# Halo tokens gathered on 16 rows, bf16 copies of w_up and w_out made during the mixer, and four buffers for the history rows

## The edit

- The hidden columns of the two halo tokens of each block are gathered (`hH`, 16 columns), and the q projection, its norm and its transposes, the z projection, the query norm of the DeltaNet and the output norm with its gate are done once, at block 29, on 16 rows. The DeltaNet's two output columns of a halo block are computed at that block and kept (`OT`), and its queries too (`YH`). The q convolution of a pair whose first block is no owned one starts at column 254 and not at 128.
- w_up and w_out are copied to bf16 tensors in HBM (`wupd`, `woutd`) by 23 DMAs of POOL's queue, held back by the norms of blocks 4 to 15; w_up and w_out are then loaded from these. The 11 copies of w_down follow the norms of blocks 16 to 26 and no longer 8 to 28.
- The history rows use four buffers (`fout`) and four semaphores in place of one, and each piece of them waits for its own chunks of the last group and not for the last chunk of all.
- `ORDER` is new for all five engines.

```diff
         assert next(stream, name) == name, name
 
 
+HB = 29
+
+
 def is_qo(b):
-    return b % 4 != 0
+    return is_own(b) or b == HB
+
+
+def is_halo(b):
+    return b % 4 == 1
 
 
 def is_own(b):
@@ -226,10 +233,11 @@
 
 
 def qo_index(b):
-    return 3 * (b // 4) + b % 4 if b >= 0 else 0
+    return 0 if b < 0 else 2 * (b // 4) + b % 2 + (1 if b < HB else 2) if is_own(b) else 2 * NQ - 1
 
 
 QO = [-1] + [b for b in range(NB) if is_qo(b)]
+RH = slice(0, 2 * NQ)
 UNITS = [(Q, hg, kb) for Q in range(NQ) for hg in range(2) for kb in range(4 * Q + 3, -1, -1)]
 NU = len(UNITS)
 SUNITS = [(s, G) for s in range(NSEQ) for G in range(NPG // 4 - 1, -1, -1)]
...
@@ -324,6 +332,8 @@
     krec = dscr("krec", [NB, 2, 128, 768], BF16)
     spod = dscr("spod", [128, 1024], BF16)
     wdnd = dscr("wdnd", [DFF, D], BF16)
+    wupd = dscr("wupd", [11, 128, DC, 512], BF16)
+    woutd = dscr("woutd", [128, DC, D], BF16)
     browd = dscr("browd", [3, 1024], BF16)
     x1d = dscr("x1d", [(NOUT + 1) * 128, D])
 
...
@@ -473,6 +483,9 @@
     skp, skt = SK[:, 0:2048], SK[:, 2048:4096].rearrange("p (a t) -> p a t", a=16)
     hO = sb(m0, "hO", [128, 128], F32)
     hoT = sb(m0, "hoT", [128, 4, 2 * NQ], F32)
+    hH = sb(m0, "hH", [128, DC, 2 * NQ], BF16)
+    YH = sb(m0, "YH", [128, 4, 2 * NQ], BF16)
+    OT = hoT
     hsm = sb(m0, "hsm", [128, 8], F32)
     ssp, satt = sb(m0, "ssp", [128, 256], BF16), sb(m0, "satt", [128, 256], BF16)
     sR = ring(m0, 2, "sR", [128, 64], BF16)
@@ -521,6 +534,7 @@
     FHo = AR[:, 5632:5808].bitcast(F32).rearrange("p (c t) -> p c t", c=44)
     XE = [s16(AR[:, 5808 + k * 320:6128 + k * 320].bitcast(F32)) for k in range(2)]
     fso = AR[:, 6448:7472].bitcast(F32)[0:32, :]
+    fout = [fso, AR[:, 7472:8496].bitcast(F32)[0:32, :]] + [xt2[0:32, k * 512:(k + 1) * 512] for k in range(2)]
     c_flat = [t[:].rearrange("p a b -> p (a b)") for t in C]
 
     FBUF = {"A": (xt2, mixb, yt), "K": (c_flat[0], E2[:].bitcast(BF16), xr), "H": (c_flat[1], A2f, yo[0])}
...
@@ -993,8 +1009,7 @@
                     k = 2 * (b // 4) + b % 2 if b >= 0 else NOUT
                     sp.dma_start(out=mixd[k * 128:(k + 1) * 128, 512:1024], in_=mdn[:]).then_inc(*mdn_dma.tick(n))
                 else:
-                    Q = b // 4
-                    sp.dma_start(out=mixdh[2 * Q:2 * Q + 2, 512:1024], in_=mdn[126:128, :]).then_inc(*mdn_dma.tick(n))
+                    sp.dma_start(out=mixdh[:, 512:1024], in_=mdn[RH, :]).then_inc(*mdn_dma.tick(n))
                 yield
 
...
@@ -1100,7 +1115,8 @@
             pe.wait_ge(*g.vacant())
             pe.wait_ge(*w_in_at(c0))
             for dc in range(DC):
-                ins = pe.matmul(g.ap[:, 0:n], lhsT=H[:, dc, 3 + q * 128:131 + q * 128], rhs=winb[:, dc, c0:c0 + n], start=dc == 0, stop=dc == DC - 1)
+                x = H[:, dc, 3 + q * 128:131 + q * 128] if q is not None else H[:, dc, :]
+                ins = pe.matmul(g.ap[0:x.shape[1], 0:n], lhsT=x, rhs=winb[:, dc, c0:c0 + n], start=dc == 0, stop=dc == DC - 1)
             ins.then_inc(g.full, 1)
 
         def norm():
...
+                if b == HB:
+                    H, q = hH, None
                 if is_qo(b):
                     project(bank("pq", b), H, q, 0)
                     yield
                     g = bank("pqT", b)
                     pe.wait_ge(*g.vacant())
                     pe.wait_ge(*proj_pool.at("qnb", b))
-                    turn(g, qnb, 4).then_inc(g.full, 1)
+                    if b == HB:
+                        for k in range(4):
+                            ins = pe.transpose(out=g.bf[:, k * 128:k * 128 + 2 * NQ], in_=qnb[RH, k * 128:(k + 1) * 128], identity=identb[RH, RH])
...
@@ -1140,7 +1163,7 @@
         def conv():
             for P, j in CONVS:
                 H = hT[P % 2]
-                t0 = 128 if j == 0 and P % 2 == 0 else 0
+                t0 = 254 if j == 0 and P % 2 == 0 else 0
                 for ch in range(4):
                     col = 1536 + (j * 4 + ch) * 128
                     g = bank("c", P, j, ch)
...
@@ -1354,7 +1397,17 @@
                     ins = pe.matmul(hs(g.ap, h), lhsT=MTb[r][:, h, :], rhs=W[:, h, :], start=True, stop=True)
                 ins.then_inc(g.full, 1)
                 yield
-                if is_qo(b):
+                if is_halo(b):
+                    g = bank("oh", b)
+                    pe.wait_ge(*g.vacant())
+                    pe.wait_ge(*gate_dve.at("in", b))
+                    pe.wait_ge(*st_act.at("vn", b))
+                    for h in range(4):
+                        pe.matmul(g.ap[:, 2 * h:2 * h + 2], lhsT=Sb[:, h, :], rhs=QdT[r][:, h, 126:128], start=True, stop=False)
+                        ins = pe.matmul(g.ap[:, 2 * h:2 * h + 2], lhsT=vnw[:, h, :], rhs=inT[r][:, h, 126:128], start=False, stop=True)
+                    ins.then_inc(g.full, 1)
+                    yield
+                if is_own(b):
                     g = bank("O", b)
                     pe.wait_ge(*g.vacant())
...
@@ -1733,6 +1797,16 @@
                     act.wait_ge(*gate_dve.at("in", b))
                     act.wait_ge(*D_.ready(3))
                 else:
+                    if is_halo(b):
+                        g = bank("gi", b)
+                        act.wait_ge(*gate_dve.at("o2", b))
+                        act.wait_ge(*g.ready())
+                        act.activation(out=Fc[:, 0:8], in_=g.ap[:, 0:8], func=AF.Exp)
+                        for h in range(4):
+                            ins = act.activation(out=Fc[:, 8 + 2 * h:10 + 2 * h], in_=g.ap[:, 8 + 2 * h:10 + 2 * h], func=AF.Exp, bias=S[:, 28 + h:29 + h])
+                        ins.then_inc(*gate_act.tick("hE", b))
+                        yield
+                        act.wait_ge(*gate_dve.at("in", b))
                     act.wait_ge(*D_.ready(1))
                 for h in range(4):
                     ins = act.activation(out=hs(Fc, h), in_=hs(D_.ap, h), func=AF.Exp, bias=S[:, 28 + h:29 + h])
...
                     dve.after(init_dve, "H0")
                 dve.wait_ge(*g.ready())
+                if is_halo(b):
+                    hcol = hH[:, :, b // 4 * 2:b // 4 * 2 + 2]
+                    if P == 0:
+                        dve.tensor_scalar(out=hcol, in0=v8(g.bf)[:, :, 126:128], scalar1=bvd[:, b:b + 1], scalar2=None, op0=ALU.mult)
+                    else:
+                        dve.tensor_copy(out=hcol, in_=v8(g.bf)[:, :, 126:128])
                 if P == 0:
                     dve.tensor_scalar(out=H[:, :, 3 + q * 128:131 + q * 128], in0=v8(g.bf), scalar1=bvd[:, b:b + 1], scalar2=None, op0=ALU.mult).then_inc(*norm_dve.tick("H", b))
...
@@ -2171,11 +2263,19 @@
                     dve.wait_ge(*gate_act.at("dec", b))
                     dve.tensor_copy(out=sdec, in_=Fc[:].rearrange("p (h s t) -> p h s t", h=4, t=TS)[:, :, :, TS - 1]).then_inc(*gate_dve.tick("sd", b))
                     yield
-                if is_qo(b):
+                if is_own(b):
                     g = bank("gi", b)
                     dve.wait_ge(*g.ready())
                     dve.wait_ge(*gate_act.at("Ei", b))
                     dve.tensor_tensor(out=inT[r][:], in0=v4(g.ap), in1=v4(Fc[:]), op=ALU.mult).then_inc(*gate_dve.tick("in", b))
+                    yield
+                if is_halo(b):
+                    g, j = bank("gi", b), b // 4 * 2
+                    dve.wait_ge(*gate_act.at("hE", b))
+                    y2, hp = Y[0][(b // 2) % 2][:, :, 254:256], [Fc[:, 8 * x:8 * x + 8].rearrange("p (h j) -> p h j", j=2) for x in range(2)]
+                    dve.tensor_tensor(out=inT[r][:, :, 126:128], in0=g.ap[:, 16:24].rearrange("p (h j) -> p h j", j=2), in1=hp[1], op=ALU.mult)
+                    dve.tensor_tensor(out=QdT[r][:, :, 126:128], in0=y2, in1=hp[0], op=ALU.mult)
+                    dve.tensor_copy(out=YH[:, :, j:j + 2], in_=y2).then_inc(*gate_dve.tick("in", b))
                     yield
                 g = bank("gA", b)
                 if b >= 0:
...
@@ -2523,8 +2637,18 @@
             yield
 
         def copies():
+            wo, wu = [i[nm].rearrange("(c p) n -> p c n", p=128) for nm in ("w_out", "w_up")]
+            for n in range(23):
+                pool.wait_ge(*norm_pool.at("h", 4 + n // 2))
+                if n == 0:
+                    pool.dma_start(out=woutd[:, :, :], in_=wo).then_inc(*wupd_dma.tick(n))
+                else:
+                    u, hf = (n - 1) // 2, (n - 1) % 2
+                    at = hf * DFF + u * 256
+                    pool.dma_start(out=wupd[u][:, :, hf * 256:(hf + 1) * 256], in_=wu[:, :, at:at + 256]).then_inc(*wupd_dma.tick(n))
+                yield
             for u in range(11):
-                pool.wait_ge(*norm_pool.at("h", 8 + 2 * u))
+                pool.wait_ge(*norm_pool.at("h", 16 + u))
                 pool.dma_start(out=wdnd[u * 256:(u + 1) * 256, :], in_=i["w_down"][u * 256:(u + 1) * 256, :]).then_inc(*wdnd_dma.tick(u))
                 yield
 
...
@@ -2687,7 +2813,8 @@
```

(68 more changed lines are left out.)

307 lines of the change are left out of this document (168 added, 139 removed).

## The computation

```python
h = rms_norm(x, g_attn_norm) * (1.0 + sc1) + sh1
proj = h @ w_in                              # q, k, v | DeltaNet q, k, v | b, a | z
o_sb = rms_norm(sb_attention(q, k_all, v_all, sb_bias, q_offset), g_sb_out)
qkv_c = jax.nn.silu(causal_dwconv(qkv_dn, dn_buf, w_dn_conv))
o_dn, s_new = gated_delta_rule(qd, kd, vd, beta, log_a, s0)
o_dn = rms_norm(o_dn, g_dn_out) * jax.nn.silu(z_gate)
x = x + gt1 * (jnp.concatenate([o_sb, o_dn], -1) @ w_out)
h2 = rms_norm(x, g_ffn_norm) * (1.0 + sc2) + sh2
up, new_ffn_buf = causal_dwconv(h2 @ w_up, ffn_buf, w_ffn_conv)   # width 3
u, gate = jnp.split(up, 2, axis=-1)
x = x + gt2 * ((jax.nn.silu(gate) * u) @ w_down)
```

## Baseline

| | before |
|---|---|
| time, median of 3 | 2751.49 us |
| profiled execution | 2738.71 us |
| its span, slowest core (4) | 2737.2 us |
| spans of the 8 cores | 2691.1 to 2737.2 us |
| granted clock, mean of each core | 0.928 to 0.939 |
| PE / ACT / DVE / POOL busy | 2226.2 / 1945.1 / 1792.9 / 994.7 us |
| DMA moved | 367.12 MB, mean 134 GB/s |
| software queue q0 (issued by POOL) | 106.46 MB, 26.4% |
| chain that ended last | PE 40%, DMA 19%, ACT 16%, DVE 11%, issue 7% |

### Its profile

The page is one execution under the profiler, slowest core; times in us unless marked ns, Lnnn a source line. Parts: engine busy times, 40 slices in busy tenths (PEclk is TensorE's granted clock), DMA queues, the critical chain, the costliest instruction groups (busy, mean ns, idle before and its releaser), DMA issues.

```text
span 2737.2 us, 66063 instructions; the slowest of 8 cores (2691.1 to 2737.2 us)
## 1 busy us (share of the span) xinstructions
PE 2226.2 (81%) x25210; PEld 1576.8 (58%) x25523; DVE 1792.9 (66%) x4327; ACT 1945.1 (71%) x3762; POOL 994.7 (36%) x887
## 2 busy tenths in 40 slices
PE   2557979889799688788778988867789999999875
PEld 1335656567576466466546656654456666666652
DVE  3566777777767666576566666634467767877783
ACT  0333767788797788688678878856688888876561
POOL 2244443423443434333343432232323333433452
PEclk8788999999899999999889999977899999999997
DMA  9676532313787879888988765499634554444535
GB/s 156 117 151 141 99 83 57 101 33 102 140 144 153 158 135 166 156 155 138 167 152 142 154 140 136 123 165 170 139 116 129 164 157 128 127 131 125 155 97 165
DMA packets 383481, 367.12 MB, mean 134 GB/s; under 512 B 167780, under 2 KB 336156, under 8 KB 382991
## 3 DMA queue, kind: packets, MB, share of 16 engines
q1 hardware_dynamic: 313423, 256.42, 36.3%
q0 software_dynamic: 69744, 106.46, 26.4%
HBM read 385.79 MB, written 55.66 MB: 161 GB/s over the span
## 4 chain that ended last, share of the span: by engine, by line
PE 40%; DMA 19%; ACT 16%; DVE 11%; issue 7%; POOL 3%; SPq 2%; another core or an unknown queue 1%; DVEq 0%; POOLq 0%; ACTq 0%
PE z L156 20%; PE pt L156 13%; ACT AR L156 7%; PE po L156 7%; DMA wide<-cache_k,s_idx 5%; DMA wide<-wide 5%; ACT early L156 2%; DVE early L156 2%; DVE C L156 2%; DVE AR L156 2%; SPq L156 2%; DMA early<-w_ada 2%; ACT E L156 1%; ACT C L156 1%; DMA kp<-knf 1%
## 5 line engine op out<-in xcount | busy, mean ns | idle before, releaser
L156 ACT ACTIVATE AR<-z 128x1024 bf16<-128x1024 f32 (+2 forms) x604 | 583.9, 967 | 211.5 <-PE z L156 194.8
L156 PE MATMUL z<-AR,cbf 128*128 128x512 bf16 (+1 forms) x942 | 267.2, 393 | 81.7 <-ACT AR L156 62.1
L156 ACT ACTIVATE AR<-AR 128x1024 bf16<-128x1024 bf16 (+3 forms) x299 | 305.8, 1023 | 13.2 <-DVE AR L156 10.4
L156 DVE TENSOR_TENSOR AR<-AR 128x1024 bf16<-128x1024 bf16 x256 | 198.2, 774 | 128.0 <-ACT AR L156 124.8
L156 POOL TENSOR_TENSOR E<-E,C 128x512 f32<-128x512 f32 (+1 forms) x99 | 121.5, 1227 | 284.6 <-ACT E L156 284.6
L156 PE MATMUL z<-QTa,AR 128*128 128x256 bf16 (+1 forms) x1152 | 178.7, 280 | 42.2 <-ACT AR L156 32.8
L156 DVE SCALAR_TENSOR_TENSOR C<-z,wfc,C 128x256 f32<-128x256 f32 x338 | 160.1, 481 | 54.4 <-ACT C L156 48.8
L156 PEld LDWEIGHTS z<-AR,cbf 128*128 128x128 bf16 x1120 | 100.3, 100 | 160.4 <-ACT AR L156 68.9
L156 PEld LDWEIGHTS z<-QTa,AR 128*128 128x128 bf16 x1152 | 102.3, 100 | 85.4 <-issue 55.2
L156 ACT ACTIVATE early<-early 128x1024 f32<-128x1024 f32 (+1 forms) x144 | 141.8, 985 | 13.0 <-DVE early L156 12.4
L156 POOL DMA_INDIRECT wide<-cache_k,s_idx x64 | 65.9, 1030 | 227.0 <-DMA wide<-wide 190.8
(11 more groups left out here) (685 smaller groups left out, 6150.3 us busy)
## 6 DMA issues: line engine op xcount, KB each, us to landing
AR<-krec SPq DMA_DIRECT2D x288, 192.0 KB
wdn<-wdnd SPq DMA_DIRECT2D x198, 256.0 KB, 3.4
xt<-xp SPq DMA_DIRECT2D x47, 512.0 KB, 4.5
krec<-rec SPq DMA_DIRECT2D x32, 384.0 KB
xr<-x1d SPq DMA_DIRECT2D x34, 256.0 KB, 3.9
wide<-w_ada POOLq DMA_DIRECT2D x16, 512.0 KB, 7.7
x1d<-xt SPq DMA_DIRECT2D x16, 512.0 KB, 3.2
yp<-yo SPq DMA_DIRECT2D x32, 256.0 KB, 2.8
```

The lines of the kernel that those rows point to most:

```text
L156: ins = make(*a, **kw)
```

## Timing with the edit

The kernel now needs 1.1% more time.

The changed kernel takes 1.0107 times the kernel before (95% interval 1.0056 to 1.0159), about 29 us more, where 97 us less was forecast. Its median is 2786.51 us of 4 runs (2759.43 to 2813.0) beside 2750.03 us of 4 runs. The profiled execution took 2778.34 us, spans 2710.6 to 2776.5 us on the eight cores, mean clocks 0.912 to 0.927 (before: 0.928 to 0.939). The metric is the slowest core; the median core ends at 2725 us in each of the other two runs, and at 2706 to 2710 us in the kernel before (means of its runs beside the experiments), so it loses less, 15 to 19 us.

A forecast was written before the change was run, and what follows sets the result against it. In the mixer no single engine was taken as full; the work of PE and ACT together, feeding each other through the attention, set the time. Gains of 50 + 20 + 27 = 97 us gave 2655 us, range 2600 to 2715.

The forecast's parts named there:

- the rival: Mixer: copies lengthen the cache-gather chain by some 130 us, eating all gains, ending at 2785 us; slower by over 1%: 0.06.
- The 20 us of the loads: Between mixer and FFN, 1800 to 1900 us, DMA full: half the bytes of w_out and w_up to read takes 20 us off.
- The 50 us of the halo work: Mixer, seven halo blocks: 63 us less PE and 49 us less ACT work, taken as 50 us of time.
- the division by the busy share: Mixer: at the busy share of 0.8 the ACT part alone is worth 60 us, of which 50 is taken.
- The 27 us of the history buffers: Kernel's end: history rows wait on one another through one buffer; four buffers and an earlier start give 27 us.

## Looking back

### Why the prediction was wrong

The forecast was 97 us off the kernel before: 50 us from the smaller work on the halo blocks, 20 us from shorter loads of w_up and w_out, 27 us from the four history buffers. The copies were priced at nothing in it. The kernel became 1.1% slower, about 29 us. The main cause is the copies of w_up and w_out to bf16, at 49 us; and of the three gains that were forecast, two did not come at all and the third came at 10 us.

**The copies, the main cause.** The forecast took the copying of w_up and w_out to bf16 beside the norms for free, and named a lengthened gather chain only as the rival, at 130 us. The copies are what makes the kernel slower: with them alone undone (and so with f32 loads) and the new sequence kept, the kernel took 0.993 of the kernel before and not 1.0107, a difference of 1.8%, 49 us (some 18 us to either side). With all steps in the old sequence the copies cost 0.7%, 19 us. The rival's time, 2785 us, is close to the measured 2786.51 us by luck: its sum was a mixer 130 us longer that eats gains of 97 us, and the mixer ended 16 us later (1915 beside 1899 us, median of the cores) with 10 us of the gains there. Its mechanism differs too: between 200 and 340 us the copies fill the DMA engines (share 1.08, without copies 0.67), single issues of SP take 12 to 20 us (without copies at most 8.0 us on that core), and PE is busy 77 us and not 108. Held back by four more norms, with POOL's table changed to suit, they cost the same later: the norm of the eighth block was in time, that of the sixteenth was 23 us late, and the mixer ended 33 us late, beside 36 us with the early copies. Whether it is their bytes or their number that costs is not shown, nor why they cost less in the old sequence.

**The 20 us of the loads.** The step read a full DMA queue and an idle PE in one stretch (1800 to 1900 us) as cause and effect. It was not: with f32 loads, 48.4 us each to land, nothing waited for them, and in one sequence the time from the 201st read of attention keys to the mixer's end is 121 us with f32 loads and 126 us with the short ones. In the kernel before the last of the sixteen loads issued there landed at 1883 us, and the first product of the FFN with w_up came at 1956 us. So the copies bought nothing at all.

**The 50 us of the halo work.** The work was sized roughly right: 48 us of PE work at full clock left the mixer (the forecast said 63) and 47 us of ACT (49), both read in a pair of kernels with most of the cache gathers cut. The step that failed is the division by the busy share, which turns work into time. With the halo rows and the history buffers alone, in the old sequence, the kernel took 0.9995 (0.996 to 1.0029), and its mixer ended 7 us later. A pacing chain of cache gathers is not the reason: without most of the gathers the kernel before took 0.9719 and the one with the halo rows and buffers 0.9745, so the halo rows gave nothing there either. On PE two thirds of the saving came back as a lower clock: in that pair busy 0.876 at a clock of 0.961 became 0.866 at 0.937. With full gathers, 53 of 76 us of added low-clock time lie around the convolutions narrowed to 5 columns, and with these alone back at 131 columns the clock there returned and the kernel took 1.0001: that narrowing saves nothing. The Trainium skill, TensorE: Matmul & The Clock Gate, section "What's actually happening", says that the throttled clock is the default and activity releases it; the runs in the old sequence agree, in that PE with 5 columns to stream got the clock of 0.73 and with 131 columns 0.89 in the same piece of the program.
**The 27 us of the history buffers.** The mechanism is right and the size was off: from the last store of the output to the end went from 35 to 25 us, 10 us. The forecast took the whole time of the 22 transfers as waiting, but 13 of them were issued ahead of the last output store, beside the FFN's last tiles: on core 4 the first at 2662 us, that store at 2702 us, the end at 2737 us.

**The new sequence** had no term. Without copies it is worth about 0.65%, 18 us (0.993 beside 0.9995, intervals that just overlap); with copies its worth is not clear of noise (1.0107 beside 1.0064). Along this path, 0 for halo and buffers, 18 off for the sequence and 49 for the copies give the measured loss of about 30 us. They do so by construction, each being the difference of two neighbouring runs, and so the sum is no check of its own.

### What to carry to other kernels

A load that fills the DMA queue is worth shortening only if something waits for it: look for the first user and the landing before pricing it, and count what the preparation moves elsewhere. Work that is taken off an engine at 0.8 busy is not time off: where streams run in a fixed order and the matrix engine's clock can fall with its work, try the part alone first. A matmul made very narrow can cost its saving in clock; here it did so where little other work stood beside it, and not where the sequence put other matmuls there.

### What the runs showed of the hardware

- Cutting the columns of 32 projection matmuls in a place from 131 to 5 made PE busy for longer there: 26.3 us of 34 at a clock of 0.73, beside 25.2 us of 34 at 0.89 with the wide ones. In another sequence of the steps, with nearly twice as many matmuls in the same 34 us, the clock with the narrow ones was 0.85 and 1.00.
- PE's busy time hardly tells of PE's work in this kernel: an estimated 48 us less work at full clock (busy time by granted clock) showed as 16 us less busy time.
- DMAs issued by POOL can hold up SP's issues: one issue of 17 KB took 19.91 us with the copies in flight and DMA at 1.08. On the eight cores the longest issue of SP from 200 to 300 us took 16.9 to 31.7 us with the copies and 6.6 to 9.2 us without them.
- 29 us of matmuls put back on PE in lumps cost 21 us; the next 29 us cost 11 us more, give or take 17 us.
